# Decode rows gather chosen key blocks, input weights are cast by the DMA, and stage seams overlap

## The diff under test

The input weights are loaded by GpSimd's queue, which casts them to bf16 straight into their place; the scale of the norm moves to the rows of x. For layer 1 these loads are issued during the decode stage of layer 0. The projections of the decode rows become eight items of stage A's first tile. Stage B is spread over the last input tile, and its work on the decode rows becomes five items of stage C (the convolution is now a product with the taps and a sum by TensorE). The choice of blocks is turned into row numbers (two halves of eight decode rows), and one gather of 128 pieces of 16 KB fetches the eight blocks of both key groups for two decode rows: 8 gathers in place of 16. There are six gather buffers, five of them filled during stage C. Three barriers a layer remain of five.

```diff
-def act_w_in(e, P, l):
-    a = P.act_w
-    e.wait_ge(P.vec_load.s, P.vec_load.at(('vec', l)))
-    for kc in range(8):
-        e.wait_ge(P.w_load[kc % NWS].s, P.w_load[kc % NWS].at((l, kc)))
-        e.activation(P.WINB[:, kc, 0:1280], P.WST[kc % NWS][:, 0:1280], AF.Identity, scale=P.wn[:, kc:kc + 1]).then_inc(a.s, a.up((l, kc)))
...
+def pool_w_in(e, P, l, kc):
+    g = P.w_load[kc]
+    e.dma_start(out=P.WINB[:, kc, :], in_=P.D['w_in'][l, kc * 128:(kc + 1) * 128, :]).then_inc(g.s, g.dma(l))
...
+def sp_enter_first(e, P, l):
 
     D = P.D
-    v = P.vec_load
     if l > 0:
-        e.wait_ge(P.pe_k.s, P.pe_k.at((l - 1, 'on', NG - 1)))
-    e.dma_start(out=P.wn, in_=D['wnorm'][l]).then_inc(v.s, v.dma())
-    for kc in range(NWS):
-        sp_w_in_load(e, P, l, kc)
-    e.dma_start(out=P.cvec, in_=D['cvec'][l]).then_inc(v.s, v.dma())
-    e.dma_start(out=P.wdw, in_=D['wdw'][l]).then_inc(v.s, v.dma())
-    e.dma_start(out=P.gqb, in_=D['g_q'][l].partition_broadcast(128)).then_inc(v.s, v.dma())
-    e.dma_start(out=P.gkb.rearrange("p a b -> p (a b)"),
-                in_=D['g_k'][l].rearrange("a b -> (a b)").partition_broadcast(128)).then_inc(v.s, v.dma(('vec', l)))
...
+def pe_enter(e, P, l):
+    if l == 0:
+        e.wait_ge(P.dve_s0.s, P.dve_s0.at('ptf'))
+        e.matmul(P.PS[7][:, 0:16], P.SEL8[0:16, :], P.PTF[0:16, :], start=True, stop=True).then_inc(P.pe_s0.s, P.pe_s0.up('idx'))
+    pe_s0_transposes(e, P, l)
+    for t in range(4):
+        pe_a_transposes(e, P, l, t)
...
+def act_enter(e, P, l):
+    if l == 0:
+        e.wait_ge(P.s0_load.s, P.s0_load.at(l))
+    a = P.act_s0
+    e.activation(P.junk[0:N], P.XS[0:N], AF.Square, accum_out=P.ssq_s[0:N, 0:1]).then_inc(a.s, a.up(('ssq', l)))
+    e.wait_ge(a.s, a.k)
+    act_a_square(e, P, l, 0)
+    act_a_square(e, P, l, 1)
+    act_s0_rows(e, P, l)
+    act_a_ht(e, P, l, 0)
+    act_a_ht(e, P, l, 1)
+    act_a_square(e, P, l, 2)
+    act_a_square(e, P, l, 3)
+    act_a_ht(e, P, l, 2)
+    act_a_ht(e, P, l, 3)
...
+def pool_enter(e, P, l):
+
+    q = P.pool_s0
+    r = P.ssq_s
+    e.wait_ge(P.act_s0.s, P.act_s0.at(('ssq', l)))
+    e.tensor_scalar(r[0:N, 1:2], r[0:N, 0:1], 1.0 / DM, EPS, ALU.mult, ALU.add).then_inc(q.s, q.up())
+    e.wait_ge(q.s, q.k)
+    e.tensor_tensor(r[0:N, 2:3], r[0:N, 1:2], P.nhalf[0:N, 0:1], ALU.pow).then_inc(q.s, q.up(('rms', l)))
+    for t in range(4):
+        pool_a_root(e, P, l, t)
+    e.wait_ge(P.vec2_load.s, P.vec2_load.at(('vec', l)))
+    e.tensor_copy(P.GAIN[:, 0:8, :], P.gqb.unsqueeze(1).to_broadcast([128, 8, 64])).then_inc(q.s, q.up())
+    e.tensor_copy(P.GAIN[:, 8:14, :].rearrange("p (b g) d -> p b g d", g=2),
+                  P.gkb.unsqueeze(2).to_broadcast([128, 3, 2, 64])).then_inc(q.s, q.up(('gain', l)))
...
+    rows = [(0, 's0', j) for j in range(len(S0_COLS))] if t == 0 else []
+    return [(b + db, n, c) for db, n, c in A_SLOTS[t % BT] if b + db >= 0] + rows
...
+    elif name == 's0':
+        c0, cw = S0_COLS[c]
+        e.wait_ge(P.act_s0.s, P.act_s0.at(('ht', l)))
+        for kc in range(8):
+            i = e.matmul(ps[0:N, 0:cw], P.HTs[:, kc, :], P.WINB[:, kc, c0:c0 + cw], start=kc == 0, stop=kc == 7)
...
+                if t == 0 and name == 'q':
+                    e.wait_ge(P.w_load[kc].s, P.w_load[kc].at(l))
+                i = e.matmul(a_result(PS[1 + j], name), HT[:, kc, cols], a_columns(P, kc, name), start=kc == 0, stop=kc == 7)
...
+    last = a_items(NT)
+    pe_b_positions(e, P, l)
+    pe_a_group(e, P, l, last[0])
+    pe_b_hidden(e, P, l)
+    for it in last[1:]:
...
+    e.scalar_tensor_tensor(P.hb[t % 2], P.XT[t % 2], P.RST[:, t:t + 1], P.WNB, ALU.mult, ALU.mult).then_inc(d.s, d.up((l, 'hb', t)))
...
+def pool_b_first(e, P, l):
+    c = P.cast_c
+    e.wait_ge(P.dve_a.s, P.dve_a.at((l, 'hb', NT - 1)))
+    for kv in range(2):
+        for g in range(2):
+            e.dma_start(out=P.w1h[kv][g * 64:g * 64 + 64], in_=P.D['w1h'][l, :, kv]).then_inc(c.s, c.dma(l))
...
+def pe_b_positions(e, P, l):
+    p = P.pe_c
+    e.wait_ge(P.cast_c.s, P.cast_c.at(l))
+    e.wait_ge(P.cast_c2.s, P.cast_c2.at(l))
+    e.wait_ge(P.dve_a.s, P.dve_a.at((l, 'kn', NT - 1)))
+    for kv in range(2):
+        for r in range(32):
+            for g in range(2):
+                pr = slice(g * 64, g * 64 + 64)
+                i = e.matmul(P.PS[kv][pr, 0:1], P.w1h[kv][pr, r, :], P.pet[pr, kv, r:r + 1], start=r == 0, stop=r == 31)
+        i.then_inc(p.s, p.up((l, 'peb', kv)))
...
+def pe_b_second(e, P, l):
+    p = P.pe_c
+    e.wait_ge(P.pool_b.s, P.pool_b.at(('w2', l)))
+    e.wait_ge(P.dve_c.s, P.dve_c.at((l, 'h', 0)))
+    e.matmul(P.PS[0][:, 0:127], P.w2K, P.H[:, 0, :], start=True, stop=True).then_inc(p.s, p.up((l, 'kc')))
+    e.wait_ge(P.dve_c.s, P.dve_c.at((l, 'h', 1)))
+    e.matmul(P.PS[1][0:127, 0:128], P.H[:, 1, :], P.w2V, start=True, stop=True).then_inc(p.s, p.up((l, 'vc')))
...
+def pool_c_start(e, P, l):
+
+    z = P.pool_c2
+    w = P.cast_w
+    e.wait_ge(P.pe_a.s, P.pe_a.at((l, 'it', NB - 1, 'cv', 1)))
+    for kc in range(8):
+        e.dma_start(out=P.WOUTB[:, kc, :], in_=P.D['w_out'][l, kc * 128:(kc + 1) * 128, :]).then_inc(w.s, w.dma())
+    w.mark(l)
+    e.wait_ge(P.pe_a.s, P.pe_a.at((l, 'it', NB - 1, 'zc', 3)))
+    e.wait_ge(P.pool_a.s, P.pool_a.k)
+    e.memset(P.QALL[64:128, 0], 0.0).then_inc(z.s, z.up())
+    e.wait_ge(z.s, z.k)
+    e.memset(P.QALL[0:64, 1], 0.0).then_inc(z.s, z.up(('queries', l)))
+    e.wait_ge(z.s, z.k)
+    for i in range(2):
+        e.memset(P.NSELT[i], 0.0).then_inc(z.s, z.up(('zero', l)))
...
+def pool_sample_rows(e, P, l):
...
+    for n in range(3):
+        pool_gather(e, P, l, 0, n)
...
+    e.wait_ge(P.row_load.s, P.row_load.at(l))
...
+    e.tensor_tensor(P.CX[0:120], P.CX[0:120], P.CW[0:120].unsqueeze(1).to_broadcast([120, 4, 256]), ALU.mult).then_inc(q.s, q.up(('cx', l)))
...
+    for n in range(3, 5):
+        pool_gather(e, P, l, 0, n)
...
+def pe_c_rows(e, P, l, b, k):
+
     s = P.pe_s
...
+    if k == 0:
+        e.wait_ge(P.pool_s.s, P.pool_s.at(('cx', l)))
+        for i4 in range(4):
+            i = e.matmul(b[0:N, 0:256], P.CSUM[0:120, i4, :], P.CX[0:120, i4, :], start=i4 == 0, stop=i4 == 3)
...
+    if 1 <= qt <= 5:
+        out.append((qt, 'd', qt - 1))
...
+NAC = 6
...
+    if br == 0:
+        at = P.IDX[:, l, n:n + 1]
+    else:
+        e.wait_ge(P.dve_t.s, P.dve_t.at((l, 'place', n // 4)))
+        at = P.PLACE[:, n:n + 1]
+    e.indirect_dma_start(out=P.AC[i % NAC], out_offset=None, in_=src[:, :],
+                         in_offset=bass.IndirectOffsetOnAxis(ap=at, axis=0)).then_inc(g.s, g.dma((l, br, n)))
+
...
+    pool_gather(e, P, l, 0, 5)
     for G in range(2):
...
+        pool_window(e, P, l, G)
+    for n in range(6, N):
         pool_gather(e, P, l, 0, n)
...
+    for u in range(4):
+        pool_gather(e, P, l, 1, u)
+    for u in range(NU):
+        G = u // 2
+        e.wait_ge(P.pe_k.s, P.pe_k.at((l, 'xt', u)))
...
+        if u + 4 < NU:
+            pool_gather(e, P, l, 1, u + 4)
+        if l + 1 < DEPTH:
+            pool_w_in(e, P, l + 1, u)
...
+def dve_t_places(e, P, l, h):
+    d = P.dve_t
+    e.wait_ge(P.pe_t.s, P.pe_t.at((l, 'places', h)))
+    e.tensor_scalar(P.PLACEF, P.PS[6 + h][:, 320:328], 4.0, float(l * P.n_phys * 8), ALU.mult, ALU.add).then_inc(d.s, d.up())
+    e.wait_ge(d.s, d.k)
+    us = slice(h * 4, h * 4 + 4)
+    e.tensor_scalar(P.PLACE[:, us], P.PLACEF[:, us], P.PIECE[:, 0:1], None, ALU.add).then_inc(d.s, d.up((l, 'place', h)))
...
+NU = N // 2
...
-    e.wait_ge(P.dve_t.s, P.dve_t.at((l, 'negpc')))
...
+    for u in range(NU + 1):
+        G, uu = divmod(u, 2)
+        if u < NU:
+            pe_k_transposes(e, P, l, u)
+        if u == 0:
+            pe_t_shares(e, P, l, 1)
+        if u == 1:
+            pe_t_places(e, P, l, 1)
+        if u > 0:
+            pe_k_values(e, P, l, u - 1)
...
             @block.sync
             def _(e):
-                sp_w_in_first(e, P, 0)
-                sp_setup(e, P)
+                sp_enter_first(e, P, 0)
                 for l in range(DEPTH):
-                    sp_w_in_rest(e, P, l)
-                    barrier(e, P, 5 * l + 1)
-                    sp_s0(e, P, l)
-                    barrier(e, P, 5 * l + 2)
+                    sp_enter_rest(e, P, l)
+                    barrier(e, P, 3 * l + 1)
                     sp_phase_a(e, P, l)
-                    barrier(e, P, 5 * l + 3)
-                    sp_phase_b(e, P, l)
                     sp_phase_c(e, P, l)
-                    barrier(e, P, 5 * l + 4)
+                    barrier(e, P, 3 * l + 2)
                     sp_sample_load(e, P, l)
                     if l + 1 < DEPTH:
-                        sp_w_in_first(e, P, l + 1)
+                        sp_enter_first(e, P, l + 1)
                     sp_sample_out(e, P, l)
-                    barrier(e, P, 5 * l + 5)
+                    barrier(e, P, 3 * l + 3)
 
             @block.tensor
             def _(e):
```

(174 more changed lines are left out.)

1060 lines of the change are left out of this document (538 added, 522 removed).

## The program it belongs to

```python
def mixer_inputs(x, pos, w_norm, w_in, g_q, g_k):
    h = rmsnorm(x, w_norm)                    # 1024 columns
    a_val, a_gate, z_a, b_in, z_b, q, kv, gate, z_c = jnp.split(h @ w_in, offs, axis=-1)   # 3096 columns
    ...                                       # q and k: rmsnorm by head, rope
    return glu, z_a, b_in, z_b, q, rows, gates, z_c

# one layer, for the prompts and again for the decode rows
y_a, cv = conv_mixer(glu, state_conv, w_dw, b_dw, ln_g, ln_b, w_pw, b_pw)      # depthwise, 31 taps
y_b, pl = pool_mixer(b_in, state_pool, pos, w_pool, pool_scale)                # trailing means
kc, vc = compress(keys), compress(values)     # blocks of 32 rows, stride 16, w1, gelu, w2
o_c = softmax(q kc) vc                        # compressed branch; its shares give a score to each block of 64 keys
idx = top_k(score, 8)                         # 33 blocks for a decode row; blocks 0, 31 and 32 are always in
o_s = softmax(q k[idx]) v[idx]                # selected branch, from cache_slc[page_table]
o_w = window attention over 256 keys
x = x + concat(y_a * silu(z_a), y_b * silu(z_b), (gated sum of o_c, o_s, o_w) * silu(z_c)) @ w_out
```

## Baseline

| | us |
|---|---|
| three runs, median (lowest to highest) | 2234.68 (2230.05 to 2236.38) |
| the profiled execution, its own time | 2230.74 |
| its span on the slowest core | 2229.2 |
| spans of the eight cores | 2192.7 to 2229.2 |
| TensorE matmul busy | 1473.1 (66%) |
| ScalarE busy | 878.1 (39%) |
| VectorE busy | 830.9 (37%) |
| GpSimd busy | 518.8 (23%) |
| DMA, software queue | 21.8% of 16 engines, 81.68 MB |
| DMA, hardware queue | 19.4% of 16 engines, 128.12 MB |

### Its profile

The page is one execution under the profiler, slowest core; times in us unless marked ns, Lnnn a source line. Parts: engine busy times, 40 slices in busy tenths (PEclk is TensorE's granted clock), DMA queues, the critical chain, the costliest instruction groups (busy, mean ns, idle before and its releaser), DMA issues.

```text
span 2229.2 us, 38711 instructions; the slowest of 8 cores (2192.7 to 2229.2 us)
## 1 busy us (share of the span) xinstructions
PE 1473.1 (66%) x12456; PEld 829.4 (37%) x12456; DVE 830.9 (37%) x2215; ACT 878.1 (39%) x1596; POOL 518.8 (23%) x627
## 2 busy tenths in 40 slices
PE   0278779723788887665614888776247888876665
PEld 0134334311344444455501443332213444445454
DVE  2234344335554432222122333342455554423312
ACT  1254333102467775332224433321025677833322
POOL 2146445441000001011102555464310000011010
PEclk9789999855899998786756999998559999986867
DMA  8711111173232212986884111112632222149685
GB/s 237 165 60 60 55 39 48 47 134 66 70 96 83 73 63 63 166 148 110 142 262 123 57 60 53 41 31 76 110 61 86 90 86 80 55 76 170 119 142 106
DMA packets 122829, 212.26 MB, mean 95 GB/s; under 512 B 47122, under 2 KB 96062, under 8 KB 111854
## 3 DMA queue, kind: packets, MB, share of 16 engines
q0 software_dynamic: 24576, 81.68, 21.8%
q1 hardware_dynamic: 98062, 128.12, 19.4%
HBM read 249.97 MB, written 49.22 MB: 134 GB/s over the span
## 4 chain that ended last, share of the span: by engine, by line
PE 47%; DMA 15%; DVE 15%; issue 9%; ACT 6%; POOL 6%; SPq 1%; DVEq 1%; ACTq 0%; POOLq 0%
PE ps L598 8%; PE ps L1428 6%; PE ps L605 5%; DMA arena<-cache_slc,IDX 4%; PE ps L1467 4%; PE ps L656 4%; PE ps L1439 4%; DMA KT<-cache_cmp,IDX 3%; DMA arena<-g_k 2%; PE ps L1723 2%; PE ps L1704 2%; DMA arena<-w_dw 2%; ACT arena L1792 2%; PE ps L1917 1%; PE ps L1892 1%
## 5 line engine op out<-in xcount | busy, mean ns | idle before, releaser
L1505 ACT ACTIVATE arena<-ps 128x512 bf16<-128x512 f32 (+4 forms) x788 | 421.0, 601 | 166.4 <-PE ps L1467 121.8
L1439 PE MATMUL ps<-arena,KA 128*128 128x512 bf16 x544 | 203.1, 380 | 42.0 <-DVE arena L1597 38.5
L1467 PEld LDWEIGHTS ps<-VX,arena 128*128 128x128 bf16 x2896 | 156.5, 97 | 176.1 <-issue 132.4
L1467 PE MATMUL ps<-VX,arena 128*128 128x65 bf16 x2896 | 206.7, 194 | 14.5 <-ACT arena L1505 7.4
L598 PE MATMUL ps<-arena 128*128 128x512 bf16 x896 | 204.4, 385 | 3.7 <-DVE arena L977 3.6
L1629 POOL MEMSET arena<- 128x1568 bf16 x2 | 2.8, 1403 | 701.6 <-SPq L227 701.6
L656 PE MATMUL ps<-arena 128*128 128x512 bf16 (+2 forms) x768 | 149.7, 352 | 0.0
L1428 PE MATMUL ps<-arena 128*128 128x512 bf16 x512 | 132.8, 407 | 19.3 <-DVE arena L1597 9.9
L598 PEld LDWEIGHTS ps<-arena 128*128 128x128 bf16 x896 | 87.6, 99 | 107.7 <-issue 10.6
L605 PE MATMUL ps<-arena 128*128 128x512 bf16 x496 | 122.4, 409 | 0.0
L1704 PE MATMUL ps<-identb,arena 128*128 128x128 bf16 x768 | 77.4, 280 | 49.4 <-ACT arena L1792 31.1
(11 more groups left out here) (354 smaller groups left out, 2624.9 us busy)
## 6 DMA issues: line engine op xcount, KB each, us to landing
arena<-w_in SPq DMA_DIRECT2D x16, 1548.0 KB, 14.2
stage<-xp SPq DMA_DIRECT2D x16, 512.0 KB, 3.3
arena<-qT_d SPq DMA_DIRECT2D x128, 64.0 KB, 3.2
arena<-xp SPq DMA_DIRECT2D x16, 512.0 KB, 4.5
x<-arena SPq DMA_DIRECT2D x16, 512.0 KB, 2.9
stage<-x SPq DMA_DIRECT2D x16, 512.0 KB, 3.3
arena<-x SPq DMA_DIRECT2D x16, 512.0 KB, 4.5
y_p<-arena SPq DMA_DIRECT2D x16, 512.0 KB, 2.7
```

The costliest lines, as they stand in the source:

```text
L1439: i = e.matmul(b[:], P.KA[:, g, keys], P.QA[qt % 3][g].rearrange("p a b -> p (a b)"), start=True, stop=mask is None)
L1467: i = e.matmul(bank[:, h4 * 65:(h4 + 1) * 65], pt[:, h4 * 128:(h4 + 1) * 128], P.VX[:, kt, 1 if kind == 'w' else 0, g, :], start=first and ...
L1505: e.activation(P.PT[C_PT[u]][0:rows, :], P.PS[C_BANK[u]][0:rows, :], AF.Exp, scale=0.125).then_inc(a.s, a.up((l, 'exp') + u))
```

## Forecast, written ahead of the run

TensorE was taken as the limit in no touched stretch; decode was priced at 8.3 us a gather. Savings of 24 + 60 + 116 + 33 + 79 = 312 us of 2,235 gave about 1,920 us, between 1,830 and 2,010.

## Timing with the edit

The kernel now needs 11.6% less time.

The changed kernel takes 1977.70 us (median of five runs, 1966.31 to 1999.96) where the one before, beside it, takes 2232.76 (2230.05 to 2236.38). The ratio is 0.8841, with an interval of 0.8817 to 0.8865: about 259 us faster, 53 less than forecast. It rests on the runs of 1966.31 and 1982.26 us, as in the other three the cores of one die, four of the eight, ran slower at a lower granted clock. The profiled execution took 1966.31 us with a span of 1964.5 on its slowest core.

A forecast was written before the change was run, and what follows sets the result against it.

The forecast's parts named there:

- entry of layer 0, less the decode projections given back: Layer 0's start: first product near 90 instead of 132 us, about 18 given back by moved projections; 24 us saved.
- entry of layer 1, the same: Layer 1's start: weights land during the decode stage, 114 us become about 35 plus 18; 60 us saved.
- seam before attention, both layers, less what attention pays: Input stage to attention: of 88 us some 20 stay, waits inside attention cost about 10; 58 a layer, 116 in all.
- decode stage of layer 0: Layer 0's decode stretches: the next layer's weights fill the shortened gather time up to 207 of 240 us; 33 saved.
- decode stage of layer 1: Layer 1's decode stretches: about 157 us of gathers and 12 us of output replace 248; 79 us saved.
- Seams and entries: Layer starts and input-to-attention seams: TensorE mostly waits there, so work can overlap; terms of 24, 60 and 116 us.
- 29 gathers in 240 us are 8.3 us each: Decode stretches of a layer: 32 gathers, three fetched earlier, leave 29 in 240 us, priced at 8.3 us each.
- Eight gathers in place of sixteen: Decode stage: now 16 and 8 gathers, five of them fetched early, leave 19, about 157 us.
- Weights for layer 1 fill up layer 0's decode stage: Layer 0's decode stage: weights, by their bytes worth six gathers, fill up to 207 of 240 us; 33 saved.
- The strongest other way: Casting queue at the constants' rate: 12.4 MB take some 600 us, about 510 exposed in layer 0; near 2,430 us; slower 0.04.

The follow-up runs named there:

- run 6: The changed kernel with layer 1's input weights issued at layer 1's start, still cast by the transfer: 1988.76 us, ratio 0.8857 against the kernel before.

## Afterwards

### Why the prediction was right on the side and some 55 us too low

The kernel became 11.6% faster, and the forecast of 1,920 us was 3% under the 1,977.7 that came. The main cause is that serial chains between the stages left TensorE's path: the entries of the layers and the seams before attention give 187 of the 264.7 us by which the two profiled spans differ, the decode stages 78. The largest single part that a run shows by itself is the decode rows' convolution. In its old form it was four rounds of load, product and sum on 16 partitions of VectorE. Two results for which TensorE waited in the seam stood behind these rounds, 15.3 and 30.3 us in layer 0 and 15.2 and 30.6 in layer 1, together 91 us (the longer wait holds the rows' norm too). With that convolution alone put back among the attention, the changed kernel's span grew from 1964.5 to 2049.4, by 84.9 us. With the barrier between the two stages alone put back, the time grew by 22 us by the ratios and 31 by the stages.

The forecast was a sum of five terms, 312 us. They came out 47 us short, so (us on the profiled core):

| term | forecast, us | measured | from |
|---|---|---|---|
| entry of layer 0, less the decode projections given back | 24 | 22 | 116.5 to 75.3, less 19 more in the first four input tiles (78.1 to 97.3) |
| entry of layer 1, the same | 60 | 57 | 98.6 to 21.8, less 20 (77.9 to 98.2) |
| seam before attention, both layers, less what attention pays | 116 | 108 | 48 + 54 from the first q product to the first scores, with the 19 + 20 of the two rows above added back, less 16 + 16 in attention |
| decode stage of layer 0 | 33 | 24 | to the selected branch 138.7 to 135.2, then to layer 1's entry 105 to 84.8 |
| decode stage of layer 1 | 79 | 54 | 251.4 to 197.1 |

- **Seams and entries.** The claim was that TensorE idles there and that the work can run beside another stage; the three terms are right within 8 us. Two prices were small misses: attention became 16 us a layer longer and not 10, and the later input tiles run 6 to 8 us longer (218.4 to 226.6 and 220.9 to 226.8). The entries came out right with some luck: 132 and 1,232 us were taken for the first products, where those on queries start at 116.5 and 1,216.6, and the new entries were put 13 to 15 us too long as well (90 for 75.3, 35 for 21.8). The reason given for the 90, that the weights still have to land, did not hold as told: they had landed by 50.1 us, and what GpSimd waited for until 57.93 was a constant of 7.9 KB that it had issued behind them.
- **"29 gathers in 240 us are 8.3 us each".** This is the step that failed, and 34 of the missing 47 us are in the two decode terms. It took the gathers, at a DMA share of 0.90, as the limit of both branches. The compressed branch hardly waits for its gathers: in the kernel before, 6.1 of its 129 us in layer 0 were waits of TensorE that ended with one. In the changed kernel, with only half of every such gather fetched, the DMA share fell from 0.79 to 0.54 and the branch still took 130.8 and 126.9 us, where 130.4 and 127.2 stood. It is a chain of TensorE's transposes and products and ScalarE's copies of 1.01 us, 29 to 34 us for each four decode rows. Prefetching two more gathers could not shorten it. By the rate, its 11 remaining gathers were to take 91 us in layer 1; it took 127.
- **Eight gathers in place of sixteen.** In the selected branch of layer 1 the time halved, from about 97 us to 49, 6.1 us for each gather and the work on it both times. This is better than 8 times 8.3, and makes up for part of the miss above. TensorE's waits that ended with a gather went from 24.7 us to 4.3, so more than half of the gain is work and waits of other kinds, halved with the number of gathers. No run took the paired gathers alone out, so that this is read from the traces and not shown by a run.
- **Weights for layer 1 fill up layer 0's decode stage.** It was said that they delay the gathers by about six gathers' worth. The selected units indeed went 15 us faster with the weights issued behind the gathers, but the end did not move (105.7 us from the first selected transposes to layer 1's first q product, where 106.6 stood): the barrier at the layer's end then opened 15 us after the last store, when the last weight load had landed. With the weights issued in layer 1 itself, the same stretch took 118.8 us. So the early loading is worth some 12 us; it is no large part of the 77 us by which layer 1's entry became shorter. With late weights the entry was still 51.2 us where 98.6 stood in the kernel before. In the kernel before, the weights were ready 44 us into that entry, and the decode rows and the first input tiles took the other 55. So the 47 us seem to come from the decode projections that left the entry and not from the cast in place; no run took the two apart.
- **The strongest other way**, a casting queue as slow as 508 KB in 24.7 us, did not come: layer 0's eight casting loads, 12.4 MB read, overlapped and had all landed by 50.1 us, and the first q product came at 75.3 us. Its price of 600 us was also twice too high by its own rate: the 508 KB are the bf16 bytes of a load that casts too, and by the same count the weights are 6.2 MB, or 300 us.

### What to carry to other kernels

A high DMA share in a stretch is no limit unless the consumers' waits end with transfers: look at what ended TensorE's idle time there before a stretch is divided into a price by transfer. Moving a chain of small steps beside a busy stage hides it only if it is short on each engine that it shares with that stage: here VectorE worked through its queue in order, and the loads awaited in it stopped TensorE for 40.63 us, as a barrier would. Before an early load is credited with a shorter entry, put a price on the same load issued late.

### What the runs showed of the hardware

- A barrier with a drain of GpSimd can be held by GpSimd's own transfers. With the weights issued behind the gathers, it opened 33.8 to 36.7 us after GpSimd's last issue on the eight cores, on each of them some 1.4 us after that load had landed (32.4 to 35.3 us). That fits a drain that waits for the landing; it was not taken apart further.
- Halving the DMA load of a stage changed nothing in its length (DMA share 0.79 to 0.54, 130.4 to 130.8 us), though the share had read 0.90 in the kernel before; there too only 6.1 us of TensorE's waits in it ended with a gather.
- A load of 96 KB on one queue took 35.4 us to land behind eight weight loads that another engine had issued, and 4.1 us without them. A constant of 7.9 KB took 40.3 us behind eight weight loads and the other constants in one queue, and 26.1 us in the kernel before, where the weights came by another queue.
